# Gated linear attention: seven block products per pair of tiles in place of plain tiles

## The diff under test

Tiles 4 to 15 of the second projection (six pairs) and all of the output projection (four pairs) become seven block products per pair. The pair's weights are cut in four blocks (A11 ... A22: halves of the contraction, the two tiles), the activations too (B11 ... B22: halves of the contraction, halves of the tokens). Each product has half of the contraction and 128 tokens. The sums of weight blocks (S1 to S4) are formed on GpSimd, those of activations (T1 to T4) on GpSimd for the second projection and on VectorE for the output projection. The products are gathered in four banks (X, Y, Q/W, Z), and ScalarE and VectorE copy and add them up. VectorE's other work in this stage is put in another order between these additions. The wait between the two projections for all tiles to be read is gone.

```diff
+        PLAIN = 2
+        Z_ORDER = (1, 2, 4, 6, 7, 5, 3)
+        BLOCK_OF = {1: ("A11", "B11", "X"), 2: ("A12", "B21", "X"), 3: ("S4", "B22", "W"), 4: ("A22", "T4", "Q"),
+                    5: ("S1", "T1", "Y"), 6: ("S2", "T2", "Y"), 7: ("S3", "T3", "Z")}
...
+                def block_chunk(sec, j, kt, tokens, out, between):
+                    n_, e = j + (8 if out else 0) - PLAIN, j % 2
+                    w = weight_blocks(sec, j, kt)
+                    pe.wait_ge(s_w[(sec["w0"] + j) % 2], 32 * ((sec["w0"] + j) // 2 + 1))
+                    for i, p in enumerate(block_order(out, j)):
+                        left, right, b = BLOCK_OF[p]
...
+                        elif p == 2:
+                            pe.wait_ge(s_bc, n_ + 1)
+                        elif p == 3:
+                            pe.wait_ge(s_bs, 4 * n_ + 4)
+                            pe.wait_ge(s_bl, n_ + 1)
+                        elif p == 4:
+                            if n_:
+                                pe.wait_ge(s_bh, n_)
...
+                        elif p == 5:
+                            pe.wait_ge(s_bu, n_ + 1)
+                        elif p == 6:
+                            pe.wait_ge(s_bs, 4 * n_ + 2)
+                        elif p == 7:
+                            pe.wait_ge(s_bs, 4 * n_ + 3)
...
+                        for k in range(kt // 2):
+                            if out and j == 0 and p == 2:
+                                pe.wait_ge(s_gz, k + 2)
+                            elif out and j == 0 and p == 4 and k % 2 == 0:
+                                pe.wait_ge(s_bz, 2 + k // 2)
+                            last = mm(sum_of(b), w[left][:, k], tokens[right][:, k], start=(k == 0 and p not in (2, 5)),
+                                      stop=(k == kt // 2 - 1), skip_group_check=p in (2, 5))
+                        last.then_inc(s_mm, 1)
+                        if i == 2:
+                            for part, args in between:
+                                part(*args)
...
-                          9: [(output, (6,)), (output, (7,))], 10: [(square_sums, (0,))], 11: [(square_sums, (1,))]}
-                for i in range(16):
+                          9: [(output, (6,)), (output, (7,))], 11: [(square_sums, (0,)), (square_sums, (1,))]}
+                for i in range(2 * PLAIN):
                     tile(i)
...
-                pe.wait_ge(s_ev, m["p2"]["t1"])
...
+                for j in range(PLAIN, 8):
+                    block_chunk(m["p2"], j, DT, y_blocks(), False, beside.get(2 * j, ()))
...
+                for j in range(4):
+                    block_chunk(m["pout"], j, 16, z_blocks(), True, ())
...
+                def low_block(sec, j, out):
...
+                    dve.wait_ge(s_mm, block_done(sec, j, 6, out))
+                    V.tensor_tensor(to, c1_of(e), sum_of("Y"), ALU.add).then_inc(s_bu, 1)
+                    dve.wait_ge(s_bu, n_ + 1)
+                    dve.wait_ge(s_mm, block_done(sec, j, 7, out))
+                    link(V.tensor_tensor(to, to, sum_of("Z"), ALU.add))
+                    V.tensor_tensor(to, to, sum_of("Q"), ALU.add).then_inc(s_bl, 1)
+                def high_blocks(sec, j, out):
...
+                    V.tensor_tensor(high_of(e)[:, 0], common_of(e), sum_of("W"), ALU.add).then_inc(s_bh, 1)
...
+                def mixed(j):
+                    dve.wait_ge(s_ev, m["p2"]["ends"][j])
+                    for i in (2 * j - DT, 2 * j - DT + 1):
+                        V.scalar_tensor_tensor(Z16[:, 8 + i], AR_[:, i], vec("gla_norm_g_2", i % 2), Z16[:, 8 + i],
+                                               ALU.mult, ALU.mult).then_inc(s_gz, 1)
...
+                    link(V.tensor_tensor(b["T2"], b["B22"], b["T1"], ALU.subtract))
+                    V.tensor_tensor(b["T4"], b["B21"], b["T2"], ALU.subtract)
+                    V.tensor_tensor(b["T3"], b["B22"], b["B12"], ALU.subtract).then_inc(s_bz, 1)
...
+                low_block(p2, 5, False)
+                high_blocks(p2, 5, False)
+                dve.wait_ge(s_gz, 1)
+                V.tensor_tensor(zb["T1"], zb["B12"], zb["B11"], ALU.subtract).then_inc(s_bz, 1)
                 dve.wait_ge(s_ga, squared + 3)
                 link(V.reciprocal(RR, RR))
                 o4 = AR_.rearrange("p (h q) t -> p h q t", q=2)
+                low_block(p2, 6, False)
                 for q in range(2):
                     ins = V.tensor_tensor(o4[:, :, q], o4[:, :, q], RR, ALU.mult)
                 link(ins)
+                high_blocks(p2, 6, False)
+                dve.wait_ge(s_bz, 1)
+                mixed(4)
+                low_block(p2, 7, False)
+                mixed(5)
+                high_blocks(p2, 7, False)
+                mixed(6)
+                mixed(7)
...
+            def weight_sums(sec, j, kt, n_):
+                c, w = sec["w0"] + j, weight_blocks(sec, j, kt)
+                pool.wait_ge(s_w[c % 2], 32 * (c // 2 + 1))
+                G.tensor_tensor(w["S1"], w["A21"], w["A22"], ALU.add).then_inc(s_bs, 1)
+                pool.wait_ge(s_bs, 4 * n_ + 1)
+                G.tensor_tensor(w["S2"], w["S1"], w["A11"], ALU.subtract).then_inc(s_bs, 1)
+                G.tensor_tensor(w["S3"], w["A11"], w["A21"], ALU.subtract).then_inc(s_bs, 1)
+                pool.wait_ge(s_bs, 4 * n_ + 2)
+                G.tensor_tensor(w["S4"], w["A12"], w["S2"], ALU.subtract).then_inc(s_bs, 1)
```

More of the change, by code:

```diff
@@ L278, in block_ffn, with proj @@
             return sec
-        def proj(chunks):
+        def proj(chunks, blocks=()):
             sec = dict(kind="proj", chunks=chunks, w0=count["w"], t0=count["t"])
             sec["ends"], n = [], sec["t0"]
-            for _, tiles in chunks:
-                n += len(tiles)
+            for j, (_, tiles) in enumerate(chunks):
+                n += 7 if j in blocks else len(tiles)
                 sec["ends"].append(n)
@@ L1616, in build @@
         s_gz = sem("gla_output_part_ready")
-        G_KET, G_ST, G_OUT, G_SQ = 1, 3, 11, 19
+        s_bt = sem("gla_token_sums_ready")
+        s_bz = sem("gla_mixed_token_sums_ready")
+        s_bs = sem("gla_weight_sums_ready")
+        s_bc = sem("gla_first_product_copied")
+        s_bx = sem("gla_first_block_read")
+        s_bu = sem("gla_second_block_sum_read")
+        s_bl = sem("gla_low_block_ready")
+        s_bh = sem("gla_high_blocks_ready")
+        PLAIN = 2
+        G_KET, G_ST, G_OUT, G_SQ = 1, 3, 11, 19
@@ new lines, in build, with sum_of, c1_of @@
+        Z_ORDER = (1, 2, 4, 6, 7, 5, 3)
+        LO, HI = slice(0, HT), slice(HT, S)
+        SILF = SIL[:, :, :].rearrange("p a b -> p (a b)")
+        BLOCK_OF = {1: ("A11", "B11", "X"), 2: ("A12", "B21", "X"), 3: ("S4", "B22", "W"), 4: ("A22", "T4", "Q"),
+                    5: ("S1", "T1", "Y"), 6: ("S2", "T2", "Y"), 7: ("S3", "T3", "Z")}
+        def sum_of(b):
+            return PS[(mixers["gla"]["p2"]["t0"] + "XQYZ".index("Q" if b == "W" else b)) % 4][:, 0:HT]
+        def c1_of(e):
+            return SILF[:, HT * e:HT * (e + 1)]
@@ new lines, in low_of, with high_of, common_of, y_blocks @@
+        def low_of(e):
+            return SILF[:, S + HT * e:S + HT * (e + 1)]
+        def high_of(e):
+            return SILF[:, 2 * S + S * e:2 * S + S * (e + 1)].rearrange("p (q t) -> p q t", q=2)
+        def common_of(e):
+            return JUNK[:, HT * e:HT * (e + 1)]
+        def y_blocks():
+            t1, t2, t3, t4 = [spare(a, 4, HT) for a in (0, 512, 1024, 5632)]
+            return dict(B11=Y[:, 0:4, LO], B12=Y[:, 0:4, HI], B21=Y[:, 4:8, LO], B22=Y[:, 4:8, HI], T1=t1, T2=t2, T3=t3, T4=t4)
@@ new lines, in z_blocks, with weight_blocks @@
+        def z_blocks():
+            t1, t2, t3, t4 = spare(6144, DT, HT), *[region(12312 + 1024 * i, [DT, HT]) for i in range(3)]
+            return dict(B11=Z16[:, 0:DT, LO], B12=Z16[:, 0:DT, HI], B21=Z16[:, DT:16, LO], B22=Z16[:, DT:16, HI],
+                        T1=t1, T2=t2, T3=t3, T4=t4)
+        def weight_blocks(sec, j, kt):
+            c, h = sec["w0"] + j, kt // 2
+            a = wide(c, kt)
+            if kt == DT:
+                s1, s2, s4 = [wslot(c)[:, 2048 + 512 * i:2560 + 512 * i].rearrange("p (k n) -> p k n", k=h) for i in range(3)]
+            elif j % 2 == 0:
+                s1, s2, s4 = [spare(1536 + 1024 * i, h, P) for i in range(3)]
+            else:
+                s1, s2, s4 = region(6168, [h, P]), region(7192, [h, P]), spare(4608, h, P)
+            return dict(A11=a[:, 0:h, 0:P], A12=a[:, h:kt, 0:P], A21=a[:, 0:h, P:2 * P], A22=a[:, h:kt, P:2 * P],
+                        S1=s1, S2=s2, S3=a[:, 0:h, P:2 * P], S4=s4)
@@ L1621, in gbank, with block_order, block_done @@
+        def block_order(out, j):
+            return Z_ORDER if out and j == 0 else ORDER
+        def block_done(sec, j, p, out):
+            return sec["ends"][j] - 7 + block_order(out, j).index(p) + 1
         def gbank(i):
@@ L1636, in gla_plan @@
```

(158 more changed lines are left out.)

## What the kernel has to compute

```python
def even_mixer_2(u, w_in, conv_w, conv_b, ..., gla_norm_g, w_out):
    xa, ga, q, k, v, g, za = jnp.split(u @ w_in, EVEN_OFFSETS, axis=-1)
    xa = causal_depthwise_conv(xa, conv_w, conv_b)
    ya = rg_lru(xa, ...) * jax.nn.gelu(ga)
    log_alpha = jax.nn.log_sigmoid(za @ gla_wa2 + gla_ba) / GLA_TAU
    o = gla_chunked(q * GLA_DK ** -0.5, k, v, log_alpha)
    yb = rms_norm(o, gla_norm_g).reshape(B_, S, GLA_HEADS * GLA_DV) * jax.nn.silu(g)
    return jnp.concatenate([ya, yb], axis=-1) @ w_out
```

## Where the time went without the edit

| | |
|---|---|
| median of three runs | 2939.76 us (2939.04 to 2943.08) |
| the profiled execution's own time | 2940.76 us |
| its span in the trace | 2938.9 us |
| mean granted TensorE clock | 0.988 |
| TensorE (PE) busy | 2823.7 us, 96% |
| weight loads (PEld) busy | 2614.6 us, 89% |
| VectorE (DVE) busy | 2041.1 us, 69% |
| ScalarE (ACT) busy | 582.3 us, 20% |
| GpSimd (POOL) busy | 291.6 us, 10% |
| chain that ended last | PE 88%, DVE 6%, DMA 2%, ACT 2% |
| second projection's matmuls (L1708), first to last start | 2013.7 to 2094.5 us |
| output projection's matmuls (L1783), first to last start | 2096.3 to 2151.4 us |

### Profiler output for the unedited kernel

The page is one execution under the profiler, slowest core; times in us unless marked ns, Lnnn a source line. Parts: engine busy times, 40 slices in busy tenths (PEclk is TensorE's granted clock), DMA queues, the critical chain, the costliest instruction groups (busy, mean ns, idle before and its releaser), DMA issues.

```text
span 2938.9 us, 59576 instructions
## 1 busy us (share of the span) xinstructions
PE 2823.7 (96%) x25892; PEld 2614.6 (89%) x25892; DVE 2041.1 (69%) x3553; ACT 582.3 (20%) x1321; POOL 291.6 (10%) x502
## 2 busy tenths in 40 slices
PE   7999998899889999999999999999999999999998
PEld 6888886787887999998899999978889999968998
DVE  6777636545555898986689889726269889853764
ACT  2000003433433102002220020034121031032201
POOL 0001002422520010010001100000000100000000
PEclk8999999999999999999999999999999999999999
DMA  7556413013006786785268868533458857723452
GB/s 286 165 186 237 139 47 111 3 46 101 18 4 203 231 293 219 254 292 187 86 215 273 276 215 278 187 116 115 140 191 264 300 194 258 264 73 101 152 186 94
DMA packets 387491, 514.17 MB, mean 175 GB/s; under 512 B 14032, under 2 KB 344976, under 8 KB 386208
## 3 DMA queue, kind: packets, MB, share of 16 engines
q1 hardware_dynamic: 347632, 366.56, 38.5%
q0 software_dynamic: 39456, 143.67, 14.0%
q10 hardware_dynamic: 144, 0.13, 0.0%
HBM read 509.28 MB, written 1.05 MB: 174 GB/s over the span
## 4 chain that ended last, share of the span: by engine, by line
PE 88%; DVE 6%; DMA 2%; ACT 2%; issue 1%; SPq 0%; DVEq 0%; ACTq 0%
PE PS L2609 39%; PE PS L2669 20%; PE PS L665 6%; PE PS L862 4%; PE PS L696 3%; PE PS L1783 2%; PE PS L1708 2%; PE PS L685 1%; PE PS L2681 1%; PE PS L1559 1%; PE PS L2529 1%; PE PS L1465 1%; PE PS L747 1%; PE PS L2547 1%; DMA W<-in_ffn_in 1%
## 5 line engine op out<-in xcount | busy, mean ns | idle before, releaser
L2609 PE MATMUL PS<-X,W 128*128 128x128 f32 x3360 | 411.9, 276 | 6.7 <-ACT X L2754 3.3
L2609 PEld LDWEIGHTS PS<-X,W 128*128 128x128 f32 x3360 | 393.2, 192 | 8.4 <-ACT JUNK L2792 4.8
L2669 PE MATMUL PS<-ARENA,W 128*128 128x128 f32 (+1 forms) x2816 | 362.2, 288 | 2.1 <-DVE ARENA L2972 1.6
L2669 PEld LDWEIGHTS PS<-ARENA,W 128*128 128x128 f32 x2816 | 346.4, 192 | 12.1 <-DVE ARENA L2972 2.0
L2896 DVE SCALAR_TENSOR_TENSOR ADAW<-ADAW,CB 128x1024 f32<-128x1024 f32 x280 | 332.5, 1220 | 0.6
L2500 POOL DMA_DIRECT2D ADAW<-in_ada_rows x272 | 144.4, 532 | 1821.2 <-DVE ADAW L2896 1476.0
L2609 PE MATMUL PS<-Y,W 128*128 128x128 f32 (+2 forms) x2096 | 312.0, 302 | 2.8 <-DVE Y L3207 1.8
L2609 PEld LDWEIGHTS PS<-Y,W 128*128 128x128 f32 x2096 | 285.2, 192 | 18.7 <-issue 1.8
L2609 PE MATMUL PS<-Y,ARENA 128*128 128x128 f32 (+2 forms) x1632 | 217.1, 286 | 2.2 <-DVE ARENA L2957 2.2
L2609 PEld LDWEIGHTS PS<-Y,ARENA 128*128 128x128 f32 x1632 | 203.1, 191 | 7.5 <-DVE ARENA L2957 3.0
L2943 DVE TENSOR_TENSOR ARENA<-W 128x1024 f32<-128x1024 f32 (+1 forms) x120 | 159.3, 1327 | 15.5 <-DMA W<-in_ffn_in 6.0
(11 more groups left out here) (479 smaller groups left out, 4128.3 us busy)
## 6 DMA issues: line engine op xcount, KB each, us to landing
ADAW<-in_ada_rows POOLq DMA_DIRECT2D x272, 512.0 KB, 4.9
W<-in_ffn_w_gu SPq DMA_DIRECT2D x88, 1024.0 KB, 7.7
W<-in_ffn_in SPq DMA_DIRECT2D x88, 1024.0 KB, 7.5
W<-in_ffn_w_down SPq DMA_DIRECT2D x32, 1408.0 KB, 9.0
W<-in_ffn_out SPq DMA_DIRECT2D x32, 1408.0 KB, 9.1
W<-in_even_w_in SPq DMA_DIRECT2D x40, 512.0 KB, 4.5
W<-in_e_w_in SPq DMA_DIRECT2D x16, 512.0 KB, 4.8
W<-in_e_w_in SPq DMA_DIRECT2D x8, 1024.0 KB, 7.3
```

The costliest lines, as they stand in the source:

```text
L2609: last = mm(block_bank(b, q, half), w[left][:, k, q * P:(q + 1) * P], yb[right][:, k], start=(k == 0 and p not in (2, 5)), stop=(k == 3), ...
L2669: last = mm(block_bank(b, 0, half), w[left][:, k], hb[right][:, k], start=(k == 0 and p not in (2, 5)), stop=(k == PAIRS - 1), skip_group_ ...
```

## On the chip

New time over old: 1.0038, so close to no change.

The changed kernel takes 2951.22 us (median of seven runs, 2947.56 to 2957.60) against 2940.16 us of seven runs of the kernel before: a ratio of 1.0038, interval 1.0026 to 1.0050. It is slower by about 11 us.

What follows compares the result with a forecast made beforehand. TensorE was taken as the bound: -9.3 us of products, -2.8 us of gaps, +6.9 us of waits on VectorE and +0.4 us for a longer read gave -4.8 us, so 2935.0 us, range 2929.5 to 2941.0.

Steps and rivals of the forecast that it cites:

- GpSimd's weight sums stay hidden: GpSimd beside TensorE's products: four sums of 512 elements, estimated at 1.3 us each, take 5.2 us beside a pair's 6.3 us.
- the last mixed pieces: Start of the output projection: they hold up its second product by some 2 us.
- The products: TensorE, both projections: 784 records at 0.112 us (87.8 us) replace 448 records (97.1 us), removing 9.3 us.
- The two gaps of 1.4 us: TensorE's gaps before the output projection and before the sums of squares, 1.4 us each, both go.
- The reciprocal: VectorE's 6.55 us reciprocal after the sixth pair makes the seventh pair's fifth product wait about 3.5 us.
- The wait behind it: Two 1.22 us multiplications after the reciprocal delay the seventh pair's high sums and eighth pair's second product by about 1.4 us.
- The longer read at the end: After the last product, a longer read adds 0.4 us.
- The way to slower that the prediction named: GpSimd's four sums take 6.7 us, every pair waits 0.4 to 0.8 us, 6 us in all: 2941 us; slower 0.10.

## Afterwards

### Why the prediction was wrong

The forecast was 2935.0 us, 4.8 us faster; the kernel became about 11 us slower and lies outside the range (2929.5 to 2941.0). The step that failed: "GpSimd's weight sums stay hidden", and with it the term of 2 us for the last mixed pieces. The sums themselves were never late; no product waited for one. But they held up VectorE. While GpSimd runs a sum that reads SBUF, a VectorE instruction with two SBUF inputs ends only after it: the instructions that mix the last two pairs took 2.45 us instead of 0.42 us, and TensorE waited 12.8 us for them in the output projection (8.94 + 1.68 + 2.14). That is the main cause, and it was isolated: with GpSimd's sums for that projection cut to one element and nothing else changed, VectorE's instructions took 0.42 us, the wait for them was gone and the kernel took 2932.9 us; with each sum split in two, an instruction took 1.37 us and the kernel 2944.1 us; with the sums started after the mixing, 2937.5 us; before the change it took 2939.0 us on the same chip.

The prediction read the prices of GpSimd's instructions and did not ask what they do to VectorE. The trace of the kernel before shows it already, in an earlier stage: L1301 adds two inputs that both lie in SBUF, and it took 0.42 or 0.43 us in 28 of its 33 executions and 0.70 us in the five that began while GpSimd worked. Its line (shortest, median and longest in ns) and one of the five:

```profile
L1301 DVE TENSOR_TENSOR ARENA<-SIL,ARENA x33: 424/425/698, 481.4 to 750.8; 128x256 f32<-128x256 f32 x33
```
```profile
531.78 1.51 POOL L1206 TENSOR_TENSOR W<-ARENA,W 128x192 f32<-128x192 f32 x2 [12.22 <-DVE ARENA L1339]
532.14 0.69 DVE L1301 TENSOR_TENSOR ARENA<-SIL,ARENA 128x256 f32<-128x256 f32 x1
```

The Trainium skill states the rule (SBUF — State Buffer, "Who interferes with whom"): a VectorE instruction with two SBUF inputs contends with a GpSimd instruction that reads SBUF, and the later one is blocked until the first has ended. The trace agrees, 2.45 us against 0.42 us. The same section says that a VectorE instruction with at most one SBUF input, outside its 2-port perf modes, does not contend. The additions in this timeline of the changed kernel agree: they take one input from PSUM and keep their 0.29 us, and only the line that reads `SIL` and `X`, both in SBUF, is slow:

```profile
2139.86 2.35 POOL L2177 TENSOR_TENSOR ADAW<-W 128x1024 f32<-128x1024 f32 x1 [18.44 <-DMA W<-in_even_w_out]
...
2140.93 0.29 DVE L2060 TENSOR_TENSOR SIL<-SIL,PS 128x128 f32<-128x128 f32 x1
2141.26 1.10 DVE L2144 SCALAR_TENSOR_TENSOR X<-SIL,HG,X 128x128 f32<-128x128 f32 x1
...
2142.28 2.35 POOL L2179 TENSOR_TENSOR ADAW<-ADAW,W 128x1024 f32<-128x1024 f32 x1
2142.33 0.29 DVE L2065 TENSOR_TENSOR JUNK<-SIL,PS 128x128 f32<-128x128 f32 x1
```

One SBUF input alone is no safeguard, though. A scalar operation (TENSOR_SCALAR) on one SBUF tensor took 0.35 us each time before, with GpSimd idle; in the changed kernel it met the sums of activations on GpSimd (1991.23 to 1996.47 us), and three of its eight took 1.36 to 1.42 us, at the pace of these sums of 1.27 us. Whether it ran in such a mode no trace says. The two lines, before and after:

```profile
L1891 DVE TENSOR_SCALAR ARENA<-ARENA,SPL x8: 346/346/353, 1986.6 to 1988.5; 128x256 f32<-128x256 f32 x8
```
```profile
L2002 DVE TENSOR_SCALAR ARENA<-ARENA,SPL x8: 341/647/1424, 1991.7 to 1997.3; 128x256 f32<-128x256 f32 x8
```

No run moved an input from SBUF to PSUM; that the place of the inputs decides is read from these comparisons.

Point by point, the rest:

- The products, counted as 9.3 us less: right in the output projection, too much in the second. At full clock 48 records of 128 columns took 5.36 us (0.1117 us each). So the output projection's 448 records are 50.0 us, and with GpSimd's sums cut to one element its stretch was 50.8 us against 55.3 us before. In the second projection the 336 records, in short runs between other products, took 39.9 us by their starts, 0.119 us each, where the 192 records before took 42.5 us: 2.5 us less, and not the 4.1 us that the count gives.
- The two gaps of 1.4 us, expected to go: half right. The one ahead of the sums of squares went; the one ahead of the output projection stayed at 1.4 us and was misread. The profile before puts it down to ScalarE's read (L1826), but that read ended at 2095.34 us and the first product began at 2096.30; the last of its weights had landed at 2096.21 (7.8 us after its issue). The load ended this wait before the change too, and the change does nothing about it.
- The reciprocal, expected to hold up the second projection's seventh pair by 3.5 us: right, 3.2 us, behind a reciprocal of 6.55 us. The wait behind it, put at 1.4 us, was 0.8 us. These 4.0 us of waits ate what the second projection gained (2.5 us of products and the gap of 1.4 us): its stretch stayed at 110.3 us, and its change alone measured 2938.8 us against 2939.0 us.
- The last mixed pieces, 2 us: mis-sized, 12.8 us, the failed step above. Without GpSimd beside them they cost nothing; the 0.37 us of waiting that is left there is for ScalarE's copy of the first product.
- The longer read at the end, 0.4 us: not seen; from the first matmul behind the projection to the feed-forward's main products it took 22.3 us after (2168.93 to 2191.18) and 22.7 us before (2151.63 to 2174.34).
- The way to slower that the prediction named, sums too slow for their pair and 2941 us: it had GpSimd but the wrong mechanism. Four sums of 512 elements took 5.1 us beside 6.3 us of products, as the prediction estimated.

The books of the output projection: 50.0 us of products, 12.76 us of waiting for VectorE and 0.37 us for ScalarE's copy make 63.1 us of the 67.6 us. Most of the other 4.5 us is the clock: after the long waits it was granted about half, and one group of 16 records took 3.04 us (2122.64 to 2125.68) where it takes 1.79 us at full clock. The 54 records that began from 2114 to 2128 us took 3.9 us more by their starts than at full clock, waits left out.

### What to carry to other kernels

Before work is moved to GpSimd, look at what VectorE does in the same stretch: each instruction of it with two SBUF inputs can cost one whole GpSimd instruction, whatever its own size, and if TensorE waits for that chain, the cost is on the critical path. Look for it in the trace that you have: a VectorE line of one shape whose longest instruction is well above its median, beside GpSimd. Keep GpSimd's elementwise work out of the stretch in which VectorE's chain sets the end (starting it later took about 12.5 us off here), or make its instructions short. In a profile such a loss looks like busy time: the mean of one VectorE line grows while its idle column stays at 0.0. And where a wait was put down to an instruction that had ended long before, look for the load that landed last before counting the wait as a gain.

### What the runs showed of the hardware

The size of the blocked instruction doesn't matter. With GpSimd's sums started only after the mixing, a VectorE addition of 128x8 elements, which takes 0.17 us elsewhere, met a sum of 2.35 us and took 2.29 us; with each sum split in two it took 1.19 us. While GpSimd had a row of sums to do, VectorE got one instruction in between each two, so the seven mixing instructions from 2101.36 to 2116.72 us took 15.4 us at GpSimd's pace; with the sums cut to one element the same seven took 2.9 us (2095.63 to 2098.56).

The one that began later waited, also where that was GpSimd. In the changed kernel a VectorE instruction with two SBUF inputs of 2048 elements ran from 2032.32 to 2034.61 us; a GpSimd sum of 512 elements that began at 2033.16 us took 2.58 us instead of 1.27 us.

After the wait of 8.94 us and again after the one of 2.14 us behind it, TensorE was granted half its clock for some microseconds (0.50 to 0.59 from 2114 to 2120, 0.50 to 0.52 from 2123 to 2126), so such waits cost more than themselves; in the kernel with the sums started later the longest single wait was 3.2 us and the clock stayed at 1.00 through the output projection. A wait of that length was not always free: the same 3.2 us in the seventh pair of the second projection left the clock at 1.00 in the profiled executions of the change and of three of the experiments, but with the sums cut to one element it was followed by 0.50 from 2082 to 2088 us, and the stretch of the second projection took 111.7 us there instead of 110.3 us.
